# Reordering residuals, weight splits and squares at the hand-overs of the latent block

### Which function is being tuned?

```python
def half_ffn(x, shift, scale, gate, g, w_gate, w_up, w_down):
    h = rmsnorm(x, g) * (1 + scale) + shift
    return x + 0.5 * gate * swiglu(h, w_gate, w_up, w_down)
...
for layer in range(DEPTH):        
    x_l = half_ffn(x_l, ...)
    h_l = rmsnorm(x_l, norm_g[layer, 1]) * (1 + mod_l[:, 4]) + mod_l[:, 3]
    y_l = fourier_na_mixer(h_l, ...) if layer % 2 == 0 else mla_mixer(h_l, ...)
    x_l = x_l + mod_l[:, 5] * y_l
    x_l = half_ffn(x_l, ...)
return rmsnorm(x_l, final_g)
```

### What was edited?

Four edits. At the end of the first three FFNs, the last weight split (high part on ACT, low part on VectorE) moves behind the last residual, and the low part of the last chunk but one moves behind that residual too. In the two mixers' output projections ACT makes the weights' high part ahead of the chunk's scaled copy and square, for all but the last unit, and VectorE follows each residual with the sum and the low part of the chunk before, then the weights' low part. Norms 2 and 5, which follow the mixers, join `SUMMED`. TensorE's matmuls with ones for each chunk are left out there.

```diff
--- before.py
+++ after.py
@@ -1690,7 +1690,7 @@
                 sp.dma_start(io["out"][:, 2 * i:2 * i + 2, :], h2[:, 2 * i:2 * i + 2, :]).then_inc(stored, 16)
             sp.wait_ge(stored, 16 * 4)
 
-        SUMMED = (1, 3, 4, 6)
+        SUMMED = (1, 2, 3, 4, 5, 6)
 
         def stats(n):
 
@@ -1869,8 +1869,10 @@
                         act_lat_square(act, n + 1, m)
                         if F == 3:
                             act.activation(h2[:, m, :], hT[:, m, :], ACT.Copy, scale=late["final_g"][:, m:m + 1]).then_inc(l_fin, 1)
-                if d < (18 if F == 3 else 22):
+                if d < (18 if F == 3 else 21):
                     act_high(act, s0 + 48 + d)
+            if F < 3:
+                act_high(act, s0 + 48 + 21)
 
         def dve_lat_ada(dve, part, i):
 
@@ -1933,13 +1935,18 @@
                     dve_residual(dve, n, m)
                     if m >= 2:
                         dve_lat_sum(dve, n + 1, m - 1)
-                if d < (18 if F == 3 else 22):
+                if d < (18 if F == 3 else 21):
                     dve_low(dve, s0 + 48 + d)
                 if F == 1 and d in BESIDE:
                     dve_lat_ada(dve, 1, 18 + BESIDE.index(d))
                 if F < 3:
                     for m in ready:
-                        dve_lat_low(dve, n + 1, m)
+                        if m < KD - 2:
+                            dve_lat_low(dve, n + 1, m)
+            if F < 3:
+                dve_lat_low(dve, n + 1, KD - 2)
+                dve_low(dve, s0 + 48 + 21)
+                dve_lat_low(dve, n + 1, KD - 1)
 
 
         LAB_U, LAB_O = (split_before[n] for n in ("abu", "abo"))
@@ -2002,9 +2009,6 @@
                     hi, lo = (yr[:, k, 0:S], yl[:, k, 0:S]) if k < 4 else (hr1[:, k - 4, 0:S], hl1[:, k - 4, 0:S])
                     last = pe_three(pe, bank[4 + st % 2][:, 0:S], LAB_O + st, k, hi, lo, i == 0, i == KD - 1)
                 last.then_inc(sp_used, 1)
-                if st >= 2:
-                    pe_lat_stat(pe, 2, st - 2)
-            pe_lat_stat(pe, 2, 6)
 
         def act_lat_ab(act):
             act_lat_root(act, 1)
@@ -2042,9 +2046,11 @@
                     act.activation(yr[:, g - 2, 0:S], bank[6 + g % 2][:, 0:S], ACT.Copy).then_inc(ab_y, 1)
             act.activation(stat[:, 0, 12:13], half[:, 2:3], ACT.Sqrt)
             for st in range(8):
+                if st < 7:
+                    act_high(act, LAB_O + st + SPLIT)
                 act_lat_high(act, 2, st)
                 act_lat_square(act, 2, st)
-                act_high(act, LAB_O + st + SPLIT)
+            act_high(act, LAB_O + 7 + SPLIT)
 
         def dve_lat_ab(dve):
             dve_lat_rstd(dve, 1)
@@ -2070,8 +2076,14 @@
                 dve.tensor_tensor(yl[:, g, 0:S], bank[6 + g % 2][:, 0:S], yr[:, g, 0:S], ALU.subtract).then_inc(ab_yl, 1)
             for st in range(8):
                 dve_residual(dve, 1, st)
-                dve_low(dve, LAB_O + st + SPLIT)
-                dve_lat_low(dve, 2, st)
+                if st >= 2:
+                    dve_lat_sum(dve, 2, st - 1)
+                if st:
+                    dve_lat_low(dve, 2, st - 1)
+                if st < 7:
+                    dve_low(dve, LAB_O + st + SPLIT)
+            dve_low(dve, LAB_O + 7 + SPLIT)
+            dve_lat_low(dve, 2, 7)
 
 
         SCALE = (P + HD) ** -0.5
@@ -2169,9 +2181,6 @@
                         pe.wait_ge(m_lo, k + 1)
                     last = pe_three(pe, bank[4 + st % 2][:, 0:S], M_O + st, k, hr1[:, k, 0:S], hl1[:, k, 0:S], k == 0, k == KD - 1)
                 last.then_inc(sp_used, 1)
-                if st >= 2:
-                    pe_lat_stat(pe, 5, st - 2)
-            pe_lat_stat(pe, 5, 6)
 
         def act_mla(act):
             act_lat_root(act, 4)
@@ -2213,9 +2222,11 @@
                     act.activation(hr1[:, h, 0:S], bank[7][:, 0:S], ACT.Copy).then_inc(a_or, 1)
             act.activation(stat[:, 0, 12:13], half[:, 2:3], ACT.Sqrt)
             for st in range(8):
+                if st < 7:
+                    act_high(act, M_O + st + SPLIT)
                 act_lat_high(act, 5, st)
                 act_lat_square(act, 5, st)
-                act_high(act, M_O + st + SPLIT)
+            act_high(act, M_O + 7 + SPLIT)
 
         def dve_rope(dve, i):
             tile = rope_tile(i)
@@ -2282,8 +2293,14 @@
                     dve.tensor_tensor(hl1[:, h, 0:S], bank[7][:, 0:S], hr1[:, h, 0:S], ALU.subtract).then_inc(m_lo, 1)
             for st in range(8):
                 dve_residual(dve, 4, st)
-                dve_low(dve, M_O + st + SPLIT)
-                dve_lat_low(dve, 5, st)
+                if st >= 2:
+                    dve_lat_sum(dve, 5, st - 1)
+                if st:
+                    dve_lat_low(dve, 5, st - 1)
+                if st < 7:
+                    dve_low(dve, M_O + st + SPLIT)
+            dve_low(dve, M_O + 7 + SPLIT)
+            dve_lat_low(dve, 5, 7)
 
         def pe_second(pe):
             pe_ffn(pe, 0)
```

### Where does the old version spend its time?

The page is one execution under the profiler, slowest core; times in us unless marked ns, Lnnn a source line. Parts: engine busy times, 40 slices in busy tenths (PEclk is TensorE's granted clock), DMA queues, the critical chain, the costliest instruction groups (busy, mean ns, idle before and its releaser), DMA issues. The chain is left out here.

```text
span 3217.3 us, 43385 instructions
## 1 busy us (share of the span) xinstructions
PE 2966.5 (92%) x15700; PEld 2384.2 (74%) x15700; DVE 2338.0 (73%) x4668; ACT 1261.5 (39%) x2941; POOL 694.6 (22%) x701
## 2 busy tenths in 40 slices
PE   8999899997778899989998899959999999999998
PEld 5877577673445587757766676739997999997898
DVE  5776776778876776687777877777754787856564
ACT  2423423233353342342322322255455544445544
POOL 1103333334433111233333332330000010000000
PEclk9999999997888899999999999979999999999999
DMA  9659999999998877999999999977761786852453
GB/s 358 223 197 401 389 418 418 418 418 415 396 370 345 318 246 276 365 411 418 418 418 418 411 418 418 418 309 231 229 227 41 250 284 231 273 170 66 159 183 105
DMA packets 202771, 1003.50 MB, mean 312 GB/s; under 512 B 23760, under 2 KB 24560, under 8 KB 136768
## 3 DMA queue, kind: packets, MB, share of 16 engines
q0 software_dynamic: 99968, 635.81, 49.3%
q1 hardware_dynamic: 100944, 361.15, 31.3%
q10 hardware_dynamic: 1648, 3.78, 0.3%
HBM read 999.57 MB, written 1.05 MB: 311 GB/s over the span
## 5 line engine op out<-in xcount | busy, mean ns | idle before, releaser
L340 PE MATMUL bank<-hT,ring 128*128 128x256 f32 x3744 | 842.6, 381 | 0.0
L340 PEld LDWEIGHTS bank<-hT,ring 128*128 128x128 f32 x3744 | 716.1, 192 | 156.5 <-issue 62.6
L1437 DVE CUSTOM_DVE_ANT_0 gring<-gring,t_tok 128x1024 f32<-128x1024 f32 x402 | 490.4, 1222 | 270.0 <-DMA gring<-in_expert_uv,idx 266.2
L467 POOL DMA_INDIRECT gring<-in_expert_uv,idx x402 | 471.7, 1173 | 903.6 <-PE bank L637 571.3
L637 PE MATMUL bank<-gring,dg 128*128 128x512 f32 x792 | 422.5, 663 | 110.1 <-ACT dg L964 110.0
L1782 DVE TENSOR_TENSOR wl<-ring,wr 128x1024 fp32r<-128x1024 f32 x309 | 377.3, 1223 | 193.9 <-ACT wr L1777 193.8
L954 ACT ACTIVATE gel<-pre 128x1 f32<-128x1 f32 x512 | 103.3, 202 | 901.9 <-DVE pre L1437 898.5
L1777 ACT ACTIVATE wr<-ring 128x1024 fp32r<-128x1024 f32 x309 | 324.6, 1056 | 315.4 <-PE bank L1788 292.5
L1786 PE MATMUL bank<-hr,wr 128*128 128x258 f32 (+1 forms) x1512 | 430.0, 284 | 0.8 <-DVE hT L1767 0.6
L1788 PE MATMUL bank<-hr,wl 128*128 128x258 f32 (+1 forms) x1512 | 426.6, 282 | 0.0
L1787 PE MATMUL bank<-hl,wr 128*128 128x258 f32 (+1 forms) x1512 | 426.5, 282 | 0.0
(11 more groups left out here) (345 smaller groups left out, 4270.8 us busy)
## 6 DMA issues: line engine op xcount, KB each, us to landing
ring<-in_stream SPq DMA_DIRECT2D x679, 512.0 KB
lat_ada<-in_ada POOLq DMA_DIRECT2D x66, 512.0 KB, 5.3
t_tok<-in_ada POOLq DMA_DIRECT2D x56, 512.0 KB, 5.2
gring<-in_ada POOLq DMA_DIRECT2D x56, 512.0 KB, 6.0
gring<-in_expert_uv,idx POOLq DMA_INDIRECT x402
na_bias_sb<-in_na_bias POOLq DMA_DIRECT2D x1, 4096.0 KB, 14.5
x<-in_x SPq DMA_DIRECT2D x2, 512.0 KB, 4.3
gs<-in_cond ACTq DMA_DIRECT2D x2, 512.0 KB, 7.8
```

The source lines that it names most:

```text
L340: last = pe.matmul(out, w[:, k * P:(k + 1) * P], act_T[:, k, :], start=(k == 0), stop=(k == KD - 1))
L467: pool.indirect_dma_start(out=pair_at(L, place_), out_offset=None, in_=io[f"expert_uv{L}"], in_offset=bass.IndirectOffsetOnAxis(ap=idx[:, ...
L1437: dve.tensor_tensor_reduce(out=rows, in0=rows, in1=t_tok[:, p // SLOTS, :], scale=1.0, scalar=0.0, op0=ALU.mult, op1=ALU.add, accum_out=pr ...
```

### How fast was the old version?

| | before |
|---|---|
| time, median of 3 runs | 3216.46 us (3216.05 to 3218.63) |
| the profiled execution | 3219.09 us |
| its span | 3217.3 us |
| mean granted TensorE clock | 0.959 |
| PE busy | 2966.5 us, 92% |
| DVE busy | 2338.0 us, 73% |
| ACT busy | 1261.5 us, 39% |
| POOL busy | 694.6 us, 22% |

### What was expected?

The prediction took TensorE to set the second block's pace except at the hand-overs changed; 12.4 us from the mixers, 5.4 from FFN-end waits and 1 from a slow stretch sum to 18.8, so about 3198 us, range 3191 to 3208.

### What happened to the run time?

The kernel now needs 0.61% less time.

| | before | after |
|---|---|---|
| time, median | 3216.55 us (4 runs, 3216.05 to 3218.63) | 3198.36 us (4 runs, 3195.85 to 3199.61) |
| ratio, 95% interval | | 0.9939 (0.9926 to 0.9952) |
| the profiled execution, its span | 3219.09, 3217.3 us | 3195.85, 3194.1 us |
| mean granted TensorE clock | 0.959 | 0.967 |
| PE busy, DVE busy, ACT busy | 2966.5, 2338.0, 1261.5 us | 2940.9, 2342.8, 1262.1 us |

The kernel became 18.2 us faster by the medians.

The account below looks back on a forecast made before the run.

Parts of the forecast that it names:

- The mixers' ring: Both mixers' output projections: a ring over ACT and VectorE sets 3.84 us between residuals; without it TensorE's 2.9 us is the limit.
- the 6.6 forecast: Mixers' output projections: seven steps between residuals gain about 0.95 us each, 6.6 us a mixer.
- some 0.3 were forecast: Mixers' exit: some 0.3 us are lost again, where TensorE still has the first seven chunks to run.
- 6.2 were forecast: Net gain of each mixer's output projection, 6.2 us, 12.4 in all, with the statistics' matmuls leaving TensorE counted in.
- one term: Mixers: new order and statistics' matmuls leaving TensorE counted together, 6.2 us a mixer, 12.4 in all.
- 5.4 us for three waits: Three FFN boundaries: with the residual first, the last chunk comes before TensorE asks for it, about 5.4 us gained.
- 1 us for one slow stretch: After the first FFN-end gap: slower matmuls, worth about 1 us, which may go with the gap.
- The risk named: High part ahead of latents' copy waits on late weight transfer, blocks ACT, few us a unit: about 3226 us; slower 0.02.

### Why was the prediction right, and where two of its terms were not?

The forecast was 3198 us; 3198.36 us were measured, 18.2 us less than before. The main cause of the gain is order on ACT and VectorE at five hand-overs of the latent block, where these two engines held up TensorE although they had idle time (in the second mixer's projection before, VectorE was busy 14.89 and ACT 14.33 us of 30.40). Followed by the residuals in the two traces, the block gained 21.5 us: 11.3 in the two mixers, 10.2 at the ends of three FFNs. Where the 3.3 us between this and the medians lie is not shown. The first 2300 us, which the change leaves alone, move by 4 us between traces, and the slow stretches of TensorE that the change removed (below) did not come at every such place in the other traces.

**The mixers' ring: right, with a term left out at the exit.** The prediction said that a ring over two engines set the 3.84 us between residuals, and that TensorE's unit would be the limit without it. The ring in the timeline of the kernel before, where each start follows the one before it:

```profile
3014.30 0.48 DVE L1767 SCALAR_TENSOR_TENSOR hT<-bank,mods,hT 128x256 f32<-128x256 f32 x1
3014.82 0.51 ACT L1737 ACTIVATE hr<-hT,gA 128x256 fp32r<-128x256 f32 x1 [2.08 <-DVE hT L1767]
3015.23 0.40 ACT L1725 ACTIVATE gs<-hT 128x256 f32<-128x256 f32 x1
3015.54 1.04 ACT L1777 ACTIVATE wr<-ring 128x1024 fp32r<-128x1024 f32 x1
...
3016.61 1.22 DVE L1782 TENSOR_TENSOR wl<-ring,wr 128x1024 fp32r<-128x1024 f32 x1 [1.83 <-ACT wr L1777]
3017.75 0.48 DVE L1749 SCALAR_TENSOR_TENSOR hl<-hT,gA,hr 128x256 fp32r<-128x256 f32 x1
3018.15 0.48 DVE L1767 SCALAR_TENSOR_TENSOR hT<-bank,mods,hT 128x256 f32<-128x256 f32 x1
```

The steps add up: 0.52 + 0.41 + 0.31 + 1.07 + 1.14 + 0.40 = 3.85 us, with each engine idle about 2 us of it. After the change residuals come 2.88 us apart, which is TensorE's 24 matmuls at 0.12 us. Seven steps gained 27.03 - 20.20 = 6.83 us, close to the 6.6 forecast. At the exit, from the last residual to the next norm's reciprocal on VectorE, which needs the norm's sum, 0.75 us were given back, where some 0.3 were forecast. TensorE sums the squares there by matmuls with ones; the second mixer's exit before (two lines) and after (three lines):

```profile
3021.49 0.59 PE L1705 MATMUL bank<-gs,ones_sb 128*128 128x256 f32 x2
3021.74 0.47 PE L1799 MATMUL bank<-hr,wr 128*128 128x258 f32 x1
...
2997.38 0.59 PE L1709 MATMUL bank<-rs,ones_sb 128*128 128x256 f32 x2
2997.81 0.59 PE L1711 MATMUL bank<-gs,ones_sb 128*128 128x256 f32 x2
2998.05 0.47 PE L1799 MATMUL bank<-hr,wr 128*128 128x258 f32 x1
```

From the start of the last residual (3018.15 and 2993.72) to the first of these it takes 3.34 and 3.66 us: 0.32 are lost because TensorE is still busy with the first seven chunks, which it used to finish while it waited. That is the 0.3 of the forecast. The term that it left out is the second matmul with ones of a norm in `SUMMED`: 0.25 us became 0.67. Up to the reciprocal each mixer gave 6.1 us, where 6.2 were forecast.

Another 0.44 us went in the FFN behind each mixer, so that 5.64 were left: 40 units of its first product took 115.74 us on TensorE instead of 115.27, spread evenly over them. That the change causes this is not shown. The third FFN ran at the slower pace as well, also with the edit at the FFN ends alone, where nothing ahead of it in the mixers was changed; and when the waits at the FFN ends were filled with matmuls of no use, the first FFN did (115.81 instead of 115.36 us), ahead of every edited place.

**Order and sums: one of them works alone.** The prediction put both into one term. With the new order alone, and the matmuls with ones left on TensorE, residuals came 3.28 us apart and each mixer gained 3.72 us. With the sums alone, in the old order, residuals stayed 3.84 us apart and the kernel took 3221.69 us, 0.12% slower (0.03% to 0.22%). Together each mixer gave 5.64 us: taking work off TensorE paid 1.9 us a mixer only once TensorE was the limit there. In the old order it gained nothing, and the second matmul with ones cost 0.44 us at each exit. The Trainium skill, page "Perfetto Trace Analysis", section "Optimization Strategies", tells the reader whose matmul engine idles to work on the engines that block the critical path. These two runs agree: the order on the blocking engines gained 7.4 us in the mixers, less work on the waiting engine gained nothing.

**The ends of the FFNs: right in kind, too small.** The prediction gave 5.4 us for three waits and 1 us for one slow stretch, 6.4 in all. With the last weight split of the three FFNs moved behind the last residual, and the mixers as before, the boundaries gave 3.59, 3.03 and 3.57 us, 10.2 in all. The waits were sized about right, though three times the 1.72 us read from the trace are 5.2: TensorE issued nothing from 2362.13 (the last matmul at 2362.01 and 0.12 us) to 2364.01 us, 1.9 us a boundary, 5.6 in all. The term that failed is the slow stretch, seen at one boundary and carried to that one only; the trace of the kernel before has it at all three, with a granted clock of 0.50 to 0.53 over more than 2 us. It cost about 1.5 us each: with the waits filled by matmuls of no use, the last chunk as late as before, the clock stayed at 1.00 and the next norms' reciprocals came 1.54, 1.50 and 1.57 us earlier. 5.6 + 4.6, and 0.1 a place because the first matmul after a wait held up the next by 0.22 us instead of 0.12, come to 10.5; up to the reciprocals the edit gained 10.6, of which 0.44 went in the third FFN at the slower pace. The stretch does not come behind every such wait, though: in the traces of three kernels with the FFN ends as before the clock fell at 7 of 9. The medians of the kernel with this edit alone gained 7.4 us (3.5 to 10.0).

So the total was hit in part by luck: 0.2 us too much in the mixers, 4.2 us too little at the FFN ends, 1.3 us lost to the slower pace in three FFNs, and 3.3 us between the block's gain and the medians.

**The risk named** was a high part that blocks ACT while it waits for a late weight transfer. After the change ACT starts each of a mixer's seven early high parts when TensorE's unit ends (in the second mixer after 0.74 to 1.28 us of idle time that TensorE ended), none behind a transfer.

**What stays open:** what sets the pace of 115.27 or 115.74 us for the same 40 units, what decides whether the clock falls behind a wait, where the 3.3 us between the block's gain and the medians lie, and why the sums alone in the old order cost 4 us by the medians, of which the second matmul with ones explains 0.9 and, in its trace, the clock that fell behind one of the longer waits 1.5.

### What carries over to other kernels?

When two engines that are each half idle hold up a third, add the start-to-start steps from one result to the next: if they sum to the period, the order is the limit, and moving the one operation that needs nothing of the ring (here the weights' high part) out of it comes before any work taken off the waiting engine. Here the order alone gained 3.72 us a mixer, the relief alone nothing, and the relief on top of the order 1.9 us. Price a wait of TensorE by its idle time and by the granted clock of the microseconds behind it, at every place where the pattern occurs and, since the clock does not fall each time, in more than one trace.

### What did the hardware show unexpectedly?

A wait of TensorE of 1.7 us, between stretches in which it was always busy, was followed at most of its places by a granted clock of 0.50 instead of 1.00 for over 2 us, about 1.5 us of time; with the wait filled by matmuls of no use the clock stayed at 1.00 at all three. It was not always so: with the FFN ends left as before, the same wait at the end of the first FFN was followed by 0.50 in one kernel's trace and by 1.00 in two others; over all three FFN ends it was 0.50 at 7 of 9. Nor does the length of the wait decide it alone. Waits of 1.2 us at the mixers' exits were followed by 1.00 in the three kernels that had them. A wait of 1.98 us in the first mixer's attention, which all six traces have, was followed by 0.50 in two and by 1.00 in four. Of the two of 3.3 us, with the squares' sums moved to VectorE in the old order, one was followed by 0.57 and one by 1.00. The Trainium skill, page "TensorE: Matmul & The Clock Gate", section "Part 1: The HAM clock gate (the "warmup" mystery)", names half and full rate as the two states, and says that how many matmuls run slow at a kernel's start varies from run to run of one kernel. The traces here agree on the two rates, with slow matmuls 0.215 us apart against 0.12; the variation at a kernel's start no run here was made to show, and what varies here is whether the clock falls behind the same wait, in kernels that differ elsewhere.
